# MoBA attention: q transposed by VectorE in 32x32 blocks, its blocks moved by GpSimd and SyncE; matmul operands moved to byte 0 modulo 2048

## The chip, the cores and the metric

The kernel runs on one core of a Trainium2 chip. The metric is the device time of one execution in microseconds; the time before is the median of three runs.

## The reference, cut to what matters

One layer of a hybrid decoder over 256 tokens and width 2048: a normalised h is multiplied by one input projection, whose columns feed 16 heads of width 128 (4 retention, 6 gated DeltaNet, 6 MoBA attention). The concatenated head outputs go through an output projection. The change is in the MoBA heads, which here have one block of 256 keys:

```
mq = rms_norm(to_heads(mq, MOBA_HEADS), q_norm_w)
mk = rms_norm(to_heads(mk, MOBA_HEADS), k_norm_w)
s_own = einsum('bhqd,bhsd->bhqs', qc, own_k) * scale - slopes * dist_own
s_own = where(own_pos <= qpos, s_own, -inf)
o = einsum('bhqs,bhsd->bhqd', softmax(s_own), own_v)
y_moba = from_heads(o_moba) * silu(mz)
```

All arithmetic is in float32. The projections split each operand into a high part (`w_hi`, first half of `hT` or `yT`) and a low part (`w_lo`, second half), and add three products.

## The kernel before

**The stream.** Every projection is one stream of units on TensorE. A unit of the first six heads is a matmul of 512 columns (line 1510, stationary `w_hi`, moving `hT`) and one of 256 (line 1511). From the seventh head on the roles change: the stationary operand is a block of 128 tokens of `hT`, the moving one 512 columns of weights; two units make three matmuls of 512 columns (lines 1532, 1534, 1535), called a triple below. From unit 1024 on the stationary operand is `yT` instead of `hT`: the output projection, 128 triples. A weight tile serves 8 units. SyncE loads it into one of 8 buffers of `w_raw`, ScalarE rounds it to `w_hi` (line 474), VectorE subtracts to get `w_lo` (line 365, a tensor_tensor of 128x1024 with two inputs). Weight tiles are made three tiles ahead.

**The order of the rest.** Each engine has its own written-out program. `stream(u)` on TensorE and `advance(u)` on ScalarE and VectorE emit the projection's work up to unit u; the work of the head pairs is put between at fixed units. The eight pairs are three DeltaNet, two retention and three MoBA; pair p has `base = 128 * (p + 1)` units, and the MoBA pairs are p = 5, 6, 7 (base 768, 896, 1024). `U_MOBA` gives the steps' units after the base: `qtr` 5, `ktr` 26, `score` 34, `pt` 54, `o` 62.

**A MoBA pair before.** ScalarE evacuates the pair's q, k, v, z to `rows` (a part of `raw`, line 501) and squares q and k (line 787). TensorE transposes q in four matmuls of 128x128 (line 1855) at unit base+5, and ScalarE copies the result from PSUM to `qT` (line 790). VectorE sums the squares (line 1368), GpSimd raises the sums to the power -0.5 (line 838), VectorE scales k by it (line 1375), TensorE transposes the scaled k at base+26 (line 1860), ScalarE copies it to `kT` (line 795), and at base+34 TensorE makes the scores from `qT` and `kT` (lines 1867 and 1868). `gate_tanh` and `gate` (lines 619 and 1114) make the output gate between these steps.

**A form of the same work that is already in the kernel.** A retention pair transposes q and k on VectorE (`dve.transpose`, line 1338: each 32x32 block in place). The blocks must still change places. For the first head GpSimd copies them in `move_blocks` (line 904: four rounds of four copies, each 32 partitions x 128 elements, a round waits for the one before); for the second head SyncE issues 16 transfers of 16 KB in `spread_qk` (line 444). `move_blocks` also places the outputs of each pair (`spread_rows`).

**Where tensors lie.** SBUF tensors are placed in the order of their declaration, each rounded up to 32 bytes. In the built program `w_raw`, `w_hi`, `w_lo` and `hT` start at 128 modulo 2048 in each partition (`w_raw` at 16512), and `yT` at 195392, which is 832 modulo 2048. `home` is the same bytes as `yT`, used for other operands before.

Of the kernel before, what the change touches and what calls it, by code (L numbers as in the profile page):

```python
# [25 lines left out]
P = 128  # L26
# [76 lines left out]
TAP_AT = {116: (1, 0), 124: (1, 1), 130: (1, 2), 142: (1, 3), 198: (2, 0), 200: (2, 1), 208: (2, 2), 220: (2, 3),  # L103
          222: (3, 0), 236: (3, 1), U_Y[2] + 7: (4, 0), U_Y[2] + 13: (4, 1), U_CHAIN[0] + 2: (5, 0), U_CHAIN[0] + 6: (5, 1)}
U_RET = {"gate": 8, "s1": 20, "gram": 45, "o": 59, "out": 83}
U_MOBA = {"qtr": 5, "ktr": 26, "score": 34, "pt": 54, "o": 62, "out": 72}


def constants():
# [26 lines left out]
def layer(nc, x, norm_w, w_in, conv_w, a_log, dt_bias, ret_norm_w, gdn_norm_w, q_norm_w, k_norm_w, w_out,  # L136
          table, out):
    ctx = ExitStack()
    with ctx:
# [5 lines left out]
        def S(name):  # L145
            if name not in sems:
                sems[name] = ctx.enter_context(nc.semaphore(name))
            return sems[name]

        w_raw = sb("w_raw", [P, NRAW, TK * 512])  # L150
        w_hi = sb("w_hi", [P, NSPLIT, TK * 512], F32R)
        w_lo = sb("w_lo", [P, NSPLIT, TK * 512], F32R)
        hT = sb("hT", [P, KC, 2, T], F32R)
        cst = sb("cst", [P, K_COLS])
        prow = sb("prow", [R_ROWS, P])
        pcol = sb("pcol", [P, R_ROWS])
# [19 lines left out]
        os_ = sb("os", [P, 2, C, P])  # L176
        on = sb("on", [P, 2, C, P])
        yf = sb("yf", [P, 2, T])
        ab = sb("ab", [P, 16, C, GDN])
        rb = sb("rb", [P, T])  # L180
        wab = sb("wab", [P, KC, QUART])
        bias = sb("bias", [P, 2, GDN])
        sm = sb("sm", [P, 128 + 44 * GDN // 2])

        with nc.sbuf_tensor("home", [P, KC * 2 * T], F32) as home:
            pass
        yT = sb("yT", [P, KC, 2, T], F32R)

        pj = [ctx.enter_context(nc.psum_tensor(f"pj{s}", [P, 512], F32)) for s in range(4)]
        mx_all = ctx.enter_context(nc.psum_tensor("mx", [P, 4, 512], F32))  # L190
# [13 lines left out]
        def turned_qk(h):  # L204

            return (mT[:, 8:12, :], vr[:, :, :])[h]

        def head_qk(h):

# [85 lines left out]
        def in_rows(p):  # L295

            return 2 * (2 * p + 2 - GDN)
# [91 lines left out]
        def _(sp):  # L389
# [48 lines left out]
            def spread_qk(p, j):  # L438

                sp.wait_ge(S("r_turned"), 2 * j + 2)  # L440
                for d in range(4):
                    for q in range(4):
                        a, i = q * QUART, (q ^ d) * QUART
                        sp.dma_start(head_qk(1)[i:i + QUART, :, a:a + QUART], turned_qk(1)[a:a + QUART, :, i:i + QUART]).then_inc(S("r_qk1"), 16)

            SPREAD_AT = {16 * (p + 1) + 10: (p, j) for p, (kind, j) in enumerate(PAIRS) if kind == "ret"}
            for n in range(TILES):
                load(n)
                if n in SPREAD_AT:
                    spread_qk(*SPREAD_AT[n])  # L450
                if n in (0, 1, 3, 5):
                    load_piece(sp, (n + 1) // 2 + 1)
                for i in {11: (0, 1), 12: (2,), 15: (3,), 24: (4, 5), 26: (6, 7)}.get(n - HEADS * TPH, ()):
                    load_x(i)
                if n == NRAW - 1:
                    sp.dma_start(bias[:, 0, :], a_log[0:1, :].broadcast_to([P, GDN])).then_inc(S("bias_in"), 16)
                    sp.dma_start(bias[:, 1, :], dt_bias[0:1, :].broadcast_to([P, GDN])).then_inc(S("bias_in"), 16)
                    sp.dma_start(cst[:, K_FIRST:], table[:, K_FIRST:]).then_inc(S("cst_in"), 16)
# [5 lines left out]
        def _(act):  # L464
# [315 lines left out]
            def mix_moba(p, j, base):  # L780
                U = {k: base + v for k, v in U_MOBA.items()}
                lg = th[:, 0:6 * P].rearrange("p (h c) -> p h c", h=2)
                pr = th[:, 6 * P:12 * P].rearrange("p (h c) -> p h c", h=2)
                advance(base + 1)
                act.wait_ge(S("ev_done"), TOK_EV + in_rows(p))
                for h in range(2):
                    act.activation(sq[:, h], rows[h][:, :, 0:2, :], ACT.Square).then_inc(S("m_sq"), 1)
                advance(U["qtr"] + 2)
                act.wait_ge(S("m_qtr"), j + 1)
                act.activation(qT, mx[3][:, :], ACT.Copy).then_inc(S("m_qT"), 1)  # L790
                gate_tanh(p)
                advance(U["ktr"] + 2)
                act.wait_ge(S("m_ktr"), j + 1)
                act.wait_ge(S("wqk"), 1)
                act.activation(kT, mx[2][:, :], ACT.Copy, scale=sm[:, 23:24]).then_inc(S("m_kT"), 1)
                advance(U["score"] + 2)
                act.wait_ge(S("score"), j + 1)
                for h in range(2):
                    for c in range(C):
                        a, b = (0, P) if c == 0 else (P, 3 * P)  # L800
                        act.activation(lg[:, h, a:b], mx[(0, 3)[h]][:, a:b], ACT.Copy,
                                       scale=sm[:, 64 + 4 * h + 2 * c:65 + 4 * h + 2 * c]).then_inc(S("m_lg"), 1)
                for n in range(4):
                    h, c = n // 2, n % 2
                    a, b = (0, P) if c == 0 else (P, 3 * P)
                    act.wait_ge(S("m_max"), 4 * j + n + 1)
                    act.activation(pr[:, h, a:b], lg[:, h, a:b], ACT.Exp, bias=sm[:, 72 + n:73 + n],
                                   accum_out=sm[:, 76 + n:77 + n]).then_inc(S("m_exp"), 1)
                advance(U["pt"] + 2)
                act.wait_ge(S("pt_psum"), 2 * j + 1)  # L810
                act.activation(kT[:, 0:3 * P], mx[2][:, 0:3 * P], ACT.Copy).then_inc(S("pt_a"), 1)
                advance(U["out"] + 20)
                split_rows(p, Y_BLOCK["moba"] + 2 * j, [0.5])
# [21 lines left out]
        def _(pool):  # L835
# [58 lines left out]

            moved = [0]

            def move_blocks(dst, src, done):

                for d in range(4):
                    if d:  # L900
                        pool.wait_ge(S("moved"), moved[0])
                    for q in range(4):
                        a, i = q * QUART, (q ^ d) * QUART
                        ins = pool.tensor_copy(dst[i:i + QUART, :, a:a + QUART], src[a:a + QUART, :, i:i + QUART])  # L904
                        if d < 3:
                            ins.then_inc(S("moved"), 1)
                            moved[0] += 1
                        else:
                            ins.then_inc(S(done), 1)
# [22 lines left out]
            def mix_moba(p, j, base):  # L932
                pool.wait_ge(S("m_norm"), j + 1)
                power(64, 80, 8).then_inc(S("m_pow"), 1)

            norms(0, 152)
            norms(1, 208)
# [19 lines left out]
        def _(dve):  # L957
# [404 lines left out]
            def mix_moba(p, j, base):  # L1362
                U = {k: base + v for k, v in U_MOBA.items()}
                lg = th[:, 0:6 * P].rearrange("p (h c) -> p h c", h=2)
                advance(base + 2)
                for h in range(2):
                    dve.wait_ge(S("m_sq"), 2 * j + h + 1)
# [120 lines left out]
        def _(pe):  # L1488
# [358 lines left out]
            def mix_moba(p, j, base):  # L1847
                U = {k: base + v for k, v in U_MOBA.items()}
                pr = th[:, 6 * P:12 * P].rearrange("p (h c) -> p h c", h=2)
                pt = [kT, qT]  # L1850
                stream(U["qtr"])
                pe.wait_ge(S("ev_done"), TOK_EV + in_rows(p))
                pe.wait_ge(S("yt_lo"), p - GDN // 2)
                for n in range(4):
                    ins = pe.transpose(mx[3][:, n * P:(n + 1) * P], rows[n // 2][:, n % 2, 0, :], ident)
                ins.then_inc(S("m_qtr"), 1)
                stream(U["ktr"])
                pe.wait_ge(S("kn"), j + 1)
                for n in range(4):
                    ins = pe.transpose(mx[2][:, n * P:(n + 1) * P], vT[:, n // 2, n % 2 * P:(n % 2 + 1) * P], ident)  # L1860
                ins.then_inc(S("m_ktr"), 1)
                stream(U["score"])
                pe.wait_ge(S("m_qT"), j + 1)
                pe.wait_ge(S("m_kT"), j + 1)
                for h in range(2):
                    bank = mx[(0, 3)[h]]
# [54 lines left out]
```

## Time and profile before

| | |
|---|---|
| time, median of 3 runs | 515.37 us (515.11 to 515.82) |
| profiled execution: its time, its span | 515.08 us, 512.9 us |
| TensorE busy | 507.0 us, 99% of the span |
| VectorE, ScalarE, GpSimd busy | 340.6, 277.6, 144.4 us |
| TensorE's share of the chain that ended last | 90% |
| q transposes of the MoBA pairs | 12 matmuls, line 1855 |

The span is what the profiler's records cover; 2.2 us of the execution's time lie around it. A matmul's record is longer than the time until the next one starts, because matmuls overlap in the array, so the times of starts tell what one costs.

### The profile page before, as it was taken

To read this page: it belongs to the slowest core of one execution; us is meant where nothing else is said; L and a number is where in the kernel's file an instruction comes from. 1 tells how busy PE (TensorE), PEld (TensorE's weight loads), DVE (VectorE), ACT (ScalarE), POOL (GpSimd) and SP (SyncE) were. 2 spreads that over 40 slices of the span, in tenths; PEclk is the share of its full clock that TensorE was granted. 3 is DMA by queue.
4 is the path that set the end of the run, shared out by engine and by line. 5 is a ranking of instruction groups with operands and counts; after the bars stand their busy time and mean duration, and the time that the engine had idled before them with its cause. 6 is when DMAs were issued, how large, how long until landed. Compare 5 with 4: busy or idle time off the path is not lost.

```text
span 512.9 us, 8906 instructions
## 1 busy us (share of the span) xinstructions
PE 507.0 (99%) x3454; PEld 425.6 (83%) x3454; DVE 340.6 (66%) x523; ACT 277.6 (54%) x455; POOL 144.4 (28%) x196
## 2 busy tenths in 40 slices
PE   8999999999999999999999999999999999999997
PEld 6888888888888888888888888888888888888885
DVE  5979999989776876564457455655467555646551
ACT  5776665754357676564537354665555456344340
POOL 5764343416131312134054115105010410330000
PEclk9999999999999999999999999999999999999999
DMA  8999646665745465573985696856765547767611
GB/s 278 314 291 251 171 125 165 183 174 152 192 117 135 124 164 146 142 191 70 277 214 140 165 230 166 219 161 179 203 167 164 176 152 226 223 187 227 247 41 41
DMA packets 151532, 92.21 MB, mean 180 GB/s; under 512 B 12515, under 2 KB 140482, under 8 KB 151490
## 3 DMA queue, kind: packets, MB, share of 16 engines
q1 hardware_dynamic: 148000, 89.46, 63.7%
q10 hardware_dynamic: 3490, 2.18, 1.6%
q8 instruction: 27, 0.44, 0.4%
q14 instruction: 15, 0.12, 0.1%
HBM read 89.00 MB, written 2.10 MB: 178 GB/s over the span
## 4 chain that ended last, share of the span: by engine, by line
PE 90%; DVE 5%; SPq 1%; DMA 1%; issue 1%; ACT 0%; ACTq 0%; POOL 0%; DVEq 0%; POOLq 0%
PE pj L1532 20%; PE pj L1535 20%; PE pj L1534 20%; PE pj L1510 11%; PE pj L1511 5%; DVE w_lo L365 2%; DVE big L1043 1%; SPq L422 1%; DMA w_raw<-in_w_in_dram 1%; PE mx L1692 1%; PE mx L1745 1%; PE pj L1588 1%; PE mx L1727 1%; PE pj L1507 1%; PE pj L1605 1%
## 5 line engine op out<-in xcount | busy, mean ns | idle before, releaser
L365 DVE TENSOR_TENSOR w_lo<-w_raw,w_hi 128x1024 fp32r<-128x1024 f32 x160 | 199.9, 1258 | 82.0 <-ACT w_hi L474 81.4
L474 ACT ACTIVATE w_hi<-w_raw 128x1024 fp32r<-128x1024 f32 x158 | 166.4, 1057 | 125.7 <-PE pj L1535 106.8
L1532 PE MATMUL pj<-w_hi,hT 128*128 128x512 f32 x320 | 126.5, 395 | 0.0
L1534 PE MATMUL pj<-w_hi,hT 128*128 128x512 f32 x320 | 126.3, 395 | 0.0
L1535 PE MATMUL pj<-w_lo,hT 128*128 128x512 f32 x320 | 124.8, 390 | 0.0
L1510 PE MATMUL pj<-hT,w_hi 128*128 128x512 f32 x300 | 109.4, 404 | 0.6 <-DVE w_lo L365 0.6
L1511 PE MATMUL pj<-hT,w_lo 128*128 128x256 f32 x300 | 83.8, 279 | 0.0
L1532 PEld LDWEIGHTS pj<-w_hi,hT 128*128 128x128 f32 x320 | 60.1, 188 | 12.2
L1535 PEld LDWEIGHTS pj<-w_lo,hT 128*128 128x128 f32 x320 | 60.1, 188 | 12.1
L1534 PEld LDWEIGHTS pj<-w_hi,hT 128*128 128x128 f32 x320 | 60.2, 188 | 11.5
L1510 PEld LDWEIGHTS pj<-hT,w_hi 128*128 128x128 f32 x300 | 56.3, 188 | 15.3 <-DVE w_lo L365 2.8
L904 POOL COPY mT<-mT 32x128 f32<-32x128 f32 x80 | 38.0, 475 | 78.8 <-DVE mT L1318 74.4
L1511 PEld LDWEIGHTS pj<-hT,w_lo 128*128 128x128 f32 x300 | 56.6, 189 | 0.5
L1532 PE MATMUL pj<-w_hi,yT 128*128 128x512 f32 x128 | 50.8, 397 | 0.0
L1535 PE MATMUL pj<-w_lo,yT 128*128 128x512 f32 x128 | 50.2, 392 | 0.0
L1534 PE MATMUL pj<-w_hi,yT 128*128 128x512 f32 x128 | 49.9, 390 | 0.0
L838 POOL TENSOR_TENSOR sm<-sm,cst 128x4 f32<-128x4 f32 (+2 forms) x12 | 16.2, 1347 | 114.4 <-DVE sm L1370 42.0
L875 POOL TENSOR_TENSOR ev<-ev 128x256 f32<-128x256 f32 x22 | 24.1, 1097 | 76.9 <-ACT ev L489 76.9
L1043 DVE SCALAR_TENSOR_TENSOR big<-raw,pcol,big 128x256 f32<-128x256 f32 x54 | 33.0, 613 | 1.4
L1535 PEld LDWEIGHTS pj<-w_lo,yT 128*128 128x128 f32 x128 | 24.0, 188 | 5.5
L1534 PEld LDWEIGHTS pj<-w_hi,yT 128*128 128x128 f32 x128 | 24.0, 188 | 5.2
L1532 PEld LDWEIGHTS pj<-w_hi,yT 128*128 128x128 f32 x128 | 24.1, 188 | 4.8
(240 smaller groups left out, 531.3 us busy)
## 6 DMA issues: line engine op xcount, KB each, us to landing
w_raw<-in_w_in_dram SPq DMA_DIRECT2D x256, 256.0 KB, 3.5
w_raw<-in_w_out_dram SPq DMA_DIRECT2D x64, 256.0 KB, 3.9
big<-in_x_dram SPq DMA_DIRECT2D x9, 256.0 KB, 4.9
out_dram<-sq ACTq DMA_DIRECT2D x7, 256.0 KB, 5.6
big<-in_x_dram SPq DMA_DIRECT2D x3, 512.0 KB, 7.4
cst<-table_dram SPq DMA_DIRECT2D x1, 682.0 KB, 11.0
kq<-vr SPq DMA_DIRECT2D x32, 16.0 KB, 1.9
big<-in_x_dram SPq DMA_DIRECT2D x2, 128.0 KB, 2.7
```

Of the source, the lines that this page charges most:

```text
L365: eng.tensor_tensor(w_lo[:, n % NSPLIT, :], w_raw[:, n % NRAW, :], w_hi[:, n % NSPLIT, :].bitcast(F32), ALU.subtract).then_inc(S("lo"), 1)
L422: sp.dma_start(dst[:, k:k + UPT // TK], src[:, k:k + UPT // TK]).then_inc(S(f"w_in{n % NRAW}"), 16)
L474: act.activation(w_hi[:, n % NSPLIT, :], w_raw[:, n % NRAW, :], ACT.Copy).then_inc(S("hi_done"), 1)
L838: return pool.tensor_tensor(sm[:, dst:dst + n], sm[:, src:src + n], cst[:, K_POW:K_POW + n], ALU.pow)
L875: pool.tensor_tensor(ev[:, n % 2, 0:T], ev[:, n % 2, 0:T], ev[:, n % 2, T:2 * T], ALU.add).then_inc(S("halves"), 1)
L904: ins = pool.tensor_copy(dst[i:i + QUART, :, a:a + QUART], src[a:a + QUART, :, i:i + QUART])
L1043: ins = dve.scalar_tensor_tensor(dst, raw_of(j, h, i, slice(k, k + T)), tap, dst, ALU.mult, ALU.add)
L1510: pe.matmul(pj[s][:, :], high, hT[:, kc].rearrange("p a t -> p (a t)"), start=first, stop=False)
L1511: ins = pe.matmul(pj[s][:, 0:T], low, hT[:, kc, 0, :], start=False, stop=False)
L1532: ins = pe.matmul(bank[:, :], src[:, kc, 0, tok], hi[:, k, :], start=first, stop=False)
L1534: pe.matmul(bank[:, :], src[:, kc, 1, tok], hi[:, k, :], start=False, stop=False)
L1535: ins = pe.matmul(bank[:, :], src[:, kc, 0, tok], lo[:, k, :], start=False, stop=last)
```

## The change

q of a MoBA pair is no longer transposed by TensorE. VectorE transposes it block by block at unit base+1 into `turned_q` (a part of `mT`), one instruction of 128x256 for each head. GpSimd copies the blocks of rounds 0 and 1 to `queries_of` (the bytes of `qT`), 8 copies for each pair, behind its power and behind both transposes. SyncE sends the blocks of rounds 2 and 3, 8 transfers for each pair, after the load of tile base/8+10. ScalarE's copy to `qT` is gone; its `gate_tanh` is placed at base+7. TensorE's step at base+5 is gone; before the scores, still at base+34, it waits for GpSimd's copies (`m_q0`) and SyncE's transfers (`m_q1`). Its wait for the evacuated rows moves to base+26.

Apart from that the declarations are put in another order: `ab`, `rb`, `bias` and a pad of 64 bytes come first, and `yT` directly behind `hT`. By the same rounding `w_raw` starts at 16512 + 768 + 1024 + 64 + 64 = 18432 = 9 x 2048, and with it `w_hi`, `w_lo`, `hT` and `yT` all start at 0 modulo 2048.

```
-U_MOBA = {"qtr": 5, "ktr": 26, "score": 34, "pt": 54, "o": 62, "out": 72}
+U_MOBA = {"gate": 7, "ktr": 26, "score": 34, "pt": 54, "o": 62, "out": 72}
...
+        ab = sb("ab", [P, 16, C, GDN])
+        rb = sb("rb", [P, T])
+        bias = sb("bias", [P, 2, GDN])
+        sb("pad", [P, QUART // 2])
         w_raw = sb("w_raw", [P, NRAW, TK * 512])
         w_hi = sb("w_hi", [P, NSPLIT, TK * 512], F32R)
         w_lo = sb("w_lo", [P, NSPLIT, TK * 512], F32R)
         hT = sb("hT", [P, KC, 2, T], F32R)
+        with nc.sbuf_tensor("home", [P, KC * 2 * T], F32) as home:
+            pass
+        yT = sb("yT", [P, KC, 2, T], F32R)
...
+        turned_q = mT[:, 8:12, :]
+        queries_of = kq[:, 1].rearrange("p c k t -> p (c k) t")
...
+            def spread_q(p, j):
+
+                sp.wait_ge(S("r_turned"), 2 * RET // 2 + 2 * j + 2)
+                for d in (2, 3):
+                    for q in range(4):
+                        a, i = q * QUART, (q ^ d) * QUART
+                        sp.dma_start(queries_of[i:i + QUART, :, a:a + QUART], turned_q[a:a + QUART, :, i:i + QUART]).then_inc(S("m_q1"), 16)
+
+            SPREAD_Q_AT = {16 * (p + 1) + 10: (p, j) for p, (kind, j) in enumerate(PAIRS) if kind == "moba"}
...
-                advance(U["qtr"] + 2)
-                act.wait_ge(S("m_qtr"), j + 1)
-                act.activation(qT, mx[3][:, :], ACT.Copy).then_inc(S("m_qT"), 1)
+                advance(U["gate"])
                 gate_tanh(p)
...
+            def move_blocks(dst, src, done, rounds=4):
+
+                for d in range(rounds):
...
             def mix_moba(p, j, base):
                 pool.wait_ge(S("m_norm"), j + 1)
                 power(64, 80, 8).then_inc(S("m_pow"), 1)
+                pool.wait_ge(S("m_pow"), j + 1)
+                pool.wait_ge(S("r_turned"), 2 * RET // 2 + 2 * j + 2)
+                move_blocks(queries_of, turned_q, "m_q0", 2)
+                pool.wait_ge(S("m_q0"), 4 * (j + 1))
...
+                advance(base + 1)
+                dve.wait_ge(S("o_psum"), p)
+                for h in range(2):
+                    dve.wait_ge(S("ev_done"), TOK_EV + in_rows(p) - 2 + 2 * h)
+                    dve.transpose(turned_q[:, 2 * h:2 * h + 2, :].rearrange("p c t -> p (c t)"), rows[h][:, :, 0, :]).then_inc(S("r_turned"), 1)
                 advance(base + 2)
...
-                stream(U["qtr"])
+                stream(U["ktr"])
                 pe.wait_ge(S("ev_done"), TOK_EV + in_rows(p))
                 pe.wait_ge(S("yt_lo"), p - GDN // 2)
-                for n in range(4):
-                    ins = pe.transpose(mx[3][:, n * P:(n + 1) * P], rows[n // 2][:, n % 2, 0, :], ident)
-                ins.then_inc(S("m_qtr"), 1)
-                stream(U["ktr"])
                 pe.wait_ge(S("kn"), j + 1)
...
                 stream(U["score"])
-                pe.wait_ge(S("m_qT"), j + 1)
+                pe.wait_ge(S("m_q0"), 4 * (j + 1))
+                pe.wait_ge(S("m_q1"), 16 * 8 * (j + 1))
                 pe.wait_ge(S("m_kT"), j + 1)
```

## Rows read from the trace of the kernel before

**Rows 1.** The page: busy time by engine, granted clock, chain that ended last.

```profile
PE 507.0 (99%) x3454; PEld 425.6 (83%) x3454; DVE 340.6 (66%) x523; ACT 277.6 (54%) x455; POOL 144.4 (28%) x196
...
PEclk9999999999999999999999999999999999999999
...
PE 90%; DVE 5%; SPq 1%; DMA 1%; issue 1%; ACT 0%; ACTq 0%; POOL 0%; DVEq 0%; POOLq 0%
```

**Rows 2.** Timeline of TensorE around the q transposes of pair 5 (start, length).

```profile
322.40 0.39 PE L1532 MATMUL pj<-w_hi,hT 128*128 128x512 f32 x1
322.64 0.60 PE L1855 MATMUL mx<-cst,raw 128*128 128x128 f32 x4
...
323.30 0.40 PE L1535 MATMUL pj<-w_lo,hT 128*128 128x512 f32 x1
```

**Rows 3.** Timeline of TensorE, undisturbed triples: stationary hT, then yT, 16 triples each.

```profile
300.64 0.39 PE L1532 MATMUL pj<-w_hi,hT 128*128 128x512 f32 x1
...
311.52 0.39 PE L1532 MATMUL pj<-w_hi,hT 128*128 128x512 f32 x1
...
470.45 0.39 PE L1532 MATMUL pj<-w_hi,yT 128*128 128x512 f32 x1
...
481.44 0.39 PE L1532 MATMUL pj<-w_hi,yT 128*128 128x512 f32 x1
```

**Rows 4.** Timeline of TensorE, units of lines 1510 and 1511: six units, then five.

```profile
100.95 0.40 PE L1510 MATMUL pj<-hT,w_hi 128*128 128x512 f32 x1
...
103.07 0.40 PE L1510 MATMUL pj<-hT,w_hi 128*128 128x512 f32 x1
...
105.19 0.39 PE L1510 MATMUL pj<-hT,w_hi 128*128 128x512 f32 x1
...
106.92 0.39 PE L1510 MATMUL pj<-hT,w_hi 128*128 128x512 f32 x1
```

**Rows 5.** Lines 904, 1338 and 444 in the retention pairs: ns min/median/max.

```profile
L904 POOL COPY kq<-mT x32: 279/288/1317, 229.0 to 283.7; 32x128 f32<-32x128 f32 x32
...
L1338 DVE STREAM_TRANSPOSE mT<-raw x2: 698/702/705, 228.2 to 274.5; 128x512 f32<-128x512 f32 x2
...
L444 SPq DMA_DIRECT2D kq<-vr x32: 594/601/741, 230.1 to 286.1; - x32
...
DMA to landing us min/median/max: 1.8/1.9/3.1
```

**Rows 6.** Timeline of GpSimd and VectorE in retention pair 4: 16 copies; two copies beside VectorE.

```profile
275.28 8.66 POOL L904 COPY kq<-mT 32x128 f32<-32x128 f32 x16 [6.27 <-DVE mT L1338]
...
276.31 1.67 POOL L904 COPY kq<-mT 32x128 f32<-32x128 f32 x2
276.61 1.23 DVE L365 TENSOR_TENSOR w_lo<-w_raw,w_hi 128x1024 fp32r<-128x1024 f32 x1 [0.24 <-ACT w_hi L474]
277.75 0.78 DVE L1114 SCALAR_TENSOR_TENSOR big<-big,raw 128x512 f32<-128x512 f32 x1
...
278.81 1.29 DVE L365 TENSOR_TENSOR w_lo<-w_raw,w_hi 128x1024 fp32r<-128x1024 f32 x1 [0.28 <-ACT w_hi L474]
```

**Rows 7.** Timeline of VectorE, GpSimd and ScalarE in MoBA pair 5.

```profile
320.56 1.37 ACT L501 ACTIVATE raw<-pj,sm 128x512 f32<-128x512 f32 x2 [0.92 <-PE pj L1535]
323.43 1.28 DVE L1368 TENSOR_REDUCE sm<-sq 128x4 f32<-128x512 f32 x2 [2.53 <-ACT sq L787]
325.00 2.14 POOL L838 TENSOR_TENSOR sm<-sm,cst 128x8 f32<-128x8 f32 x1 [9.69 <-DVE sm L1370]
327.18 0.69 DVE L1375 TENSOR_TENSOR vT<-raw,sm 128x512 f32<-128x512 f32 x1 [0.39 <-POOL sm L838]
327.79 2.35 DVE L365 TENSOR_TENSOR w_lo<-w_raw,w_hi 128x1024 fp32r<-128x1024 f32 x2
...
331.05 1.22 DVE L365 TENSOR_TENSOR w_lo<-w_raw,w_hi 128x1024 fp32r<-128x1024 f32 x1 [0.91 <-ACT w_hi L474]
```

**Rows 8.** Timeline at pair 5's scores: the first weight load.

```profile
333.34 0.42 PEld L1867 LDWEIGHTS mx<-kq 128*128 128x128 f32 x2
```

More of the change, by code:

```diff
@@ L178, in layer @@
         yf = sb("yf", [P, 2, T])
-        ab = sb("ab", [P, 16, C, GDN])
-        rb = sb("rb", [P, T])
         wab = sb("wab", [P, KC, QUART])
-        bias = sb("bias", [P, 2, GDN])
         sm = sb("sm", [P, 128 + 44 * GDN // 2])
-        with nc.sbuf_tensor("home", [P, KC * 2 * T], F32) as home:
-            pass
-        yT = sb("yT", [P, KC, 2, T], F32R)
         pj = [ctx.enter_context(nc.psum_tensor(f"pj{s}", [P, 512], F32)) for s in range(4)]
@@ L450, in _ @@
                     spread_qk(*SPREAD_AT[n])
+                elif n in SPREAD_Q_AT:
+                    spread_q(*SPREAD_Q_AT[n])
                 if n in (0, 1, 3, 5):
@@ L895, in _ @@
             moved = [0]
-            def move_blocks(dst, src, done):
-                for d in range(4):
+            def move_blocks(dst, src, done, rounds=4):
+                for d in range(rounds):
                     if d:
@@ L904, in move_blocks @@
                         ins = pool.tensor_copy(dst[i:i + QUART, :, a:a + QUART], src[a:a + QUART, :, i:i + QUART])
-                        if d < 3:
+                        if d < rounds - 1:
                             ins.then_inc(S("moved"), 1)
```

## Prediction

> **What bounds the kernel now.** I read the page first. TensorE is busy 507.0 of 512.9 us, its clock is granted in full from the first slice to the last, and it is 90% of the chain that ended last [rows 1]. So I ask of each part of the change only whether it takes time out of TensorE's stream or puts a wait into it; the other engines matter where TensorE waits for them. Next I read TensorE's timeline by starts, around the q transposes [rows 2] and in undisturbed stretches [rows 3, 4]. Then I read the form of the same work that is already there, the retention pairs: what a block copy, a block transpose and a block transfer take [rows 5], and how a copy fares beside VectorE [rows 6]. Last come the stretch of pair 5 into which the new work goes [rows 7] and the moment at which the scores need it [rows 8].
>
> **Removed: 12 transposes on TensorE.** From the start of the matmul ahead of them (322.40) to the start of the second one behind them (323.30) pass 0.90 us [rows 2]. Without them it would be two spacings. A spacing is 10.88 us / 48 = 0.2267 us (16 triples from 300.64 to 311.52 [rows 3]), two are 0.45 us. So a pair's transposes cost 0.45 us, the restart of the stream included, and three pairs 1.34 us. This is on the path.
>
> **Removed: ScalarE's copy; moved: its gate.** ScalarE is no part of the chain here, and it gets shorter. I cost this at nothing. TensorE's wait for the evacuated rows moves 21 units later, and at base+5 it had cost nothing: the transposes start 0.24 us behind the matmul before them [rows 2].
>
> **Added on VectorE: two block transposes a pair.** 128x512 takes 0.70 us [rows 5]; for 128x256 the bounds are half of that and all of it, and I take 0.4 us, near the half, since the elements are halved. VectorE stands idle for 2.53 us before the reduce of 323.43, because it waits for ScalarE's squares [rows 7]. The first transpose can run at about 321, the second behind the evacuation that ends at 320.56 + 1.37 = 321.93, so it ends at 322.3 to 322.7, ahead of 323.43. Behind the new waits in VectorE's queue stands only that reduce, which waits longer for ScalarE. If this cover were gone, k would be scaled up to 0.8 us later, at about 328.7, with its transposes due at 330.4 before: still no wait for TensorE.
>
> **Added on SyncE: 8 transfers a pair.** An issue takes 0.60 us, at most 0.74. They start at 322.5; at the longest each, the last is issued at 322.5 + 7 x 0.74 = 327.7 and lands at most 3.1 us later [rows 5], at 330.8. The scores need it at 332.9 (below), so 2.1 us are to spare. Queued behind are weight loads, from tile base/8+11 on, which is rounded at unit base+64, some 64 x 0.34 = 22 us after the base; SyncE is held for 8 x 0.60 = 4.8 us, half of what it is in a retention pair. Cost nothing; without this cover a load would be as much as 4.8 us late.
>
> **Added on GpSimd: 8 copies a pair, the part that decides.** A copy alone takes 0.29 us, at most 1.32 [rows 5]. The long ones are those beside a VectorE instruction that reads two SBUF inputs. Of the two copies that begin at 276.31 the first takes its 0.29 us; the second starts at about 276.67, just behind the start of a subtraction (276.61 to 277.84), and ends at 276.31 + 1.67 = 277.98, 0.14 us behind it and 0.23 us behind the start of the next such instruction (277.75). A later subtraction with a copy running takes 1.29 us instead of 1.23 [rows 6]. So I count: a copy that starts in such an instruction ends 0.15 us after it, one copy gets in between two that follow each other, and one that has started first runs through while the subtraction takes 0.06 us more.
>
> Pair 5 by this rule, with 0.06 us between copies. GpSimd's power ends at 327.14; VectorE's scaling of k starts at 327.18, ahead of the first copy, and is followed by two subtractions up to 330.14 and one at 331.05 [rows 7]. That one waits for ScalarE's rounding, which waits for TensorE, and TensorE is now 0.45 us early, so it starts at 330.60; the two copies let in delay the two subtractions to about 330.30. Copy 1 ends at 328.02, copy 2 at 329.2, copy 3 at 330.45, copy 4 runs from 330.51 to 330.80, 0.09 us ahead of the subtraction, which now ends at 331.89. Copy 5 ends at 332.04, and copies 6 to 8 take three times 0.35 us: 333.08.
>
> The scores' first weight load starts at 333.34 [rows 8], now 0.45 us earlier: 332.89. TensorE learns of the last copy some 0.03 us after its end (VectorE started 327.18 behind the power's 327.14 [rows 7]), at 333.11. It waits 0.2 us, with everything behind it, in each of three pairs: 0.6 us back. Bounds: if copy 4 loses its 0.09 us race it ends at 332.04, copy 8 at 333.43, and the wait is 0.57 us a pair, 1.7 in all. At the mean that a retention pair gives (16 copies in 8.66 us, 0.54 us each [rows 6]), 8 copies would end at 327.2 + 4.3 = 331.5 and there would be no wait: 0. I take 0.6, because the 4.4 us of two-input work in this stretch are known and the retention mean holds less of it.
>
> **Moved: the operands.** Triples with `hT` stationary take 0.680 us, with `yT` 10.99/16 = 0.687 us [rows 3]. The moving operand, the shapes and the clock are the same; what differs is the stationary tensor, and that it starts at 832 modulo 2048 where all the others start at 128. The longer spacing holds steadily through the stretch. In the changed kernel `yT` stands to the weights as `hT` does. If place is the reason, 128 triples gain 128 x 0.0069 = 0.88 us. For the `hT` stages 128 becomes 0, but they keep their places relative to each other. No row shows an operand at 0, so the price is open both ways: I take nothing. Bounds: from a loss of the same 0.0069 us in each of 320 triples (2.2 us) to a gain that takes all units of the first heads to their better spacing: these take 2.12/6 = 0.353 us in one stretch and 1.73/5 = 0.346 in another, with the same operands [rows 4]. With 300 units about half in each, a gain or a loss of 300 x 0.0035 = 1.05 us.
>
> The Trainium skill's page "SBUF — State Buffer" (the note on cachelines under Door 1) says that what pays is crossing a 16-byte line. 128, 832 and 0 are all multiples of 16, so by it the move is worth nothing and the sum below would be 0.9 us higher; the 0.007 us a triple that these rows show would then have another cause.
>
> **The sum.** -1.34 + 0.6 - 0.88 = -1.62 us. On the profiled execution's own 515.08 us that gives 513.5; it lies 0.06% below the median of the runs, 515.37, from which I get **513.7 us**.
>
> **Rivals.** The measurement tells about 0.2% (1.03 us) from no change, so faster is below 514.3 and slower above 516.4.
>
> The place of `yT` is worth nothing: -1.34 + 0.6 gives 514.6. For it: the output projection's tiles come with other transfers than the heads', and those could disturb as well. Against it: the spacing is steady and the same over tens of triples, as no passing traffic would make it. Chance 0.17.
>
> GpSimd loses the race for copy 4: -1.34 + 1.7 - 0.88 gives 514.9. For it: the margin is 0.09 us. Chance 0.14.
>
> GpSimd is done in time, because less stands in its way than I count: 513.1. Chance 0.10.
>
> Place gains beyond `yT`, from the first heads' units: 513.7 - 1.05 = 512.7. Chance 0.07. The skill's page "TensorE: Matmul & The Clock Gate", section "Back-to-back issue gap", gives 216 ns for 512 columns at full clock, where the rows here show 227. In rows: at 2.4 GHz 512 columns need 213 ns, and if the surplus of 13.3 ns came from the place and went, some 1,700 matmuls of 512 columns would give back 22.9 us: 491 us. Against it: `hT` at 128 and `yT` at 832 differ by 2 ns a matmul, not by 13. Chance 0.02.
>
> The other side: operands at byte 0 meet each other worse than at 128, since both are read at once from like places. It decides at the `hT` stages: +2.2 us there and +1.05 us for the first heads' units put it at 513.7 + 3.2 = 516.9, slower. It comes out slower from a loss of 2.7 us on, 2 ns for each of the 1,300 matmuls of 512 columns that aren't the output projection's. For it: the same instructions take two spacings in one kernel [rows 4], so something of this size exists. Against it: their relation does not change. Chance 0.10.
>
> **How the numbers follow.** My forecast, 0.40: gain by `yT` and a short wait. Faster is the forecast, the case of GpSimd in time and the two gains by place: 0.59. Same is the other two: 0.31. Slower is 0.10. The range from 512.4 to 515.6 us holds the first four cases whole, 0.81, and most of the case at 512.7; it leaves out the loss and the large gain.
>
> **What the profile would show.** The 12 matmuls of line 1855's kind gone, and no gap of 0.9 us at base+5. A triple with `yT` at 0.680 us. TensorE idle before the scores of each MoBA pair by about 0.2 us, released by GpSimd's copy and not by a transfer. The eighth copy 5.9 us behind the power's end. The prediction is wrong if the triples of either stage change to another length than 0.680, if the wait is near 0 or above 0.5 us, or if a transfer ends it.

## The result, and the profile after

The changed kernel takes 511.79 us (median of 6 runs, 511.29 to 511.99), the kernel before in the same session 515.15 us (514.79 to 515.82): a ratio of 0.9932, 95% interval 0.9919 to 0.9945. It is 3.36 us faster, where I had forecast 1.6 us, and it lies 0.6 us below my range. The profiled execution took 511.29 us with a span of 509.5 us, against 515.08 and 512.9 before.

The page after, in the parts that answer to [rows 1]: busy time, granted clock, the chain that ended last, and the costliest group of the first heads' units with its idle time.

```profile
PE 504.4 (99%) x3442; PEld 424.6 (83%) x3442; DVE 342.9 (67%) x529; ACT 275.5 (54%) x452; POOL 162.3 (32%) x220
...
PEclk9999999999999999999999999999999999999999
...
PE 99%; POOL 0%; DVE 0%; DVEq 0%; issue 0%; POOLq 0%
...
L1532 PE MATMUL pj<-hT,w_hi 128*128 128x512 f32 x300 | 109.3, 404 | 0.0
```

The same group on the page before:

```profile
L1510 PE MATMUL pj<-hT,w_hi 128*128 128x512 f32 x300 | 109.4, 404 | 0.6 <-DVE w_lo L365 0.6
```

Twelve matmuls have gone, as the change says. But the chain tells of something else too: TensorE's share went from 90% to 99%, and VectorE, SyncE and the transfers have dropped out of it. The 0.6 us that TensorE stood idle for `w_lo` in the first heads has gone as well. The change says nothing of that.

**Where the time went.** Three matmuls cut TensorE's time into parts: the first of the four of `cst,vT` near 36 us (A), the first of `cst,ab` near 59 us (B), and the last of the kernel (C). Timeline of TensorE, first the kernel before, then the changed one (start, length):

```profile
36.47 0.51 PE L1663 MATMUL mx<-cst,vT 128*128 128x12 f32 x4
...
59.58 0.60 PE L1681 MATMUL mx<-cst,ab 128*128 128x128 f32 x4
...
508.68 0.40 PE L1535 MATMUL pj<-w_lo,yT 128*128 128x512 f32 x1
```

```profile
36.60 0.51 PE L1685 MATMUL mx<-cst,vT 128*128 128x12 f32 x4
...
58.61 0.60 PE L1703 MATMUL mx<-cst,ab 128*128 128x128 f32 x4
...
505.34 0.39 PE L1557 MATMUL pj<-w_lo,yT 128*128 128x512 f32 x1
```

From A to B: 23.11 us before, 22.01 after. From B to C: 449.10 and 446.73. So of the 3.34 us at C, 0.97 had been gained by 59 us, long before the first MoBA pair, whose scores come at 332 us, and 2.37 after it. My sum speaks only of the second part.

**The q transposes** of line 1855 are gone, and nothing stands in their place at base+5: seven triples follow each other there, evenly spaced (4.76 / 7 = 0.680 us):

```profile
317.75 0.39 PE L1554 MATMUL pj<-w_hi,hT 128*128 128x512 f32 x1
...
322.51 0.39 PE L1554 MATMUL pj<-w_hi,hT 128*128 128x512 f32 x1
```

**The triples with `yT`**, against the last two of [rows 3]: 16 of them in 10.88 us, 0.680 us each.

```profile
468.17 0.39 PE L1554 MATMUL pj<-w_hi,yT 128*128 128x512 f32 x1
...
479.05 0.39 PE L1554 MATMUL pj<-w_hi,yT 128*128 128x512 f32 x1
```

**GpSimd, VectorE and SyncE in pair 5**, against [rows 7]: the block transposes, the power, the scaling of k with the subtractions behind it, the eight copies in one row, and the eight transfers.

```profile
319.56 0.44 DVE L1386 STREAM_TRANSPOSE mT<-raw 128x256 f32<-128x256 f32 x1
320.71 0.45 DVE L1386 STREAM_TRANSPOSE mT<-raw 128x256 f32<-128x256 f32 x1 [0.71 <-ACT raw L516]
...
325.78 0.69 DVE L1397 TENSOR_TENSOR vT<-raw,sm 128x512 f32<-128x512 f32 x1 [0.39 <-POOL sm L851]
326.39 2.54 DVE L369 TENSOR_TENSOR w_lo<-w_raw,w_hi 128x1024 fp32r<-128x1024 f32 x2
329.30 1.23 DVE L369 TENSOR_TENSOR w_lo<-w_raw,w_hi 128x1024 fp32r<-128x1024 f32 x1 [0.38 <-ACT w_hi L489]
```

```profile
323.74 2.01 POOL L851 TENSOR_TENSOR sm<-sm,cst 128x8 f32<-128x8 f32 x1 [9.68 <-DVE sm L1392]
325.81 5.91 POOL L917 COPY kq<-mT 32x128 f32<-32x128 f32 x8
```

```profile
321.18 6.06 SPq L456 DMA_DIRECT2D kq<-mT  x8
```

**The scores of pair 5**, weight loads and then matmuls, and the row of the waits (us in total, times, longest):

```profile
331.76 0.30 PEld L1886 LDWEIGHTS mx<-kq 128*128 128x128 f32 x2 [0.21 <-POOL kq L917]
```

```profile
331.59 0.39 PE L1557 MATMUL pj<-w_lo,hT 128*128 128x512 f32 x1
331.81 0.44 PE L1886 MATMUL mx<-kq 128*128 128x128 f32 x2
...
332.99 0.58 PE L1554 MATMUL pj<-w_hi,hT 128*128 128x512 f32 x1
```

```profile
PEld mx L1886 <- POOL kq L917: 0.6, 3, 0.2
```

The forecast of the wait was right: three waits of 0.2 us, ended by GpSimd's copies. And still the first score matmul starts 0.22 us behind the matmul before it, which is a plain spacing. What was late is the weight load, and it has some room to be late in. The next part measures how much.

### The profile page after: what moved, and what is told of

It reads as the page before. It is cut to its first block, busy times and chain, and to the rows that moved or that the text cites. A ratio compares the mean times of both kernels' runs of the same rounds, so it can differ in the third digit from the quotient of the medians.

```text
span 509.5 us, 8939 instructions
## 1 busy us (share of the span) xinstructions
PE 504.4 (99%) x3442; PEld 424.6 (83%) x3442; DVE 342.9 (67%) x529; ACT 275.5 (54%) x452; POOL 162.3 (32%) x220
## 4 chain that ended last, share of the span: by engine, by line
PE 99%; POOL 0%; DVE 0%; DVEq 0%; issue 0%; POOLq 0%
PE pj L1554 20%; PE pj L1557 20%; PE pj L1556 20%; PE pj L1532 14%; PE pj L1533 7%; PE pj L1610 3%; PE pj L1619 1%; PE mx L1714 1%; PE pj L1529 1%; PE mx L1581 1%; PE mx L1749 1%; PE mx L1767 1%; PE pj L1627 1%; PE mx L1825 1%; PE mx L1887 1%; PE pj L1528 1%
## 5 line engine op out<-in xcount | busy, mean ns | idle before, releaser
L917 POOL COPY mT<-mT 32x128 f32<-32x128 f32 x80 | 40.4, 506 | 60.1 <-issue 45.7
L917 POOL COPY kq<-mT 32x128 f32<-32x128 f32 x56 | 32.0, 571 | 11.2 <-DVE mT L1355 8.0
L1556 PEld LDWEIGHTS pj<-w_hi,yT 128*128 128x128 f32 x128 | 24.0, 188 | 4.9
```

The costliest lines, as they stand in the source:

```text
L1556: pe.matmul(bank[:, :], src[:, kc, 1, tok], hi[:, k, :], start=False, stop=False)
```

## The experiments

In the tables A, B and C are the starts of the three matmuls above, in each kernel's profiled execution.

### Each half alone

`q_only` is the changed kernel with the old order of the declarations, `place_only` the kernel before with the new one.

```diff
 # q_only, against the changed kernel
-        ab = sb("ab", [P, 16, C, GDN])
-        rb = sb("rb", [P, T])
-        bias = sb("bias", [P, 2, GDN])
-        sb("pad", [P, QUART // 2])
         w_raw = sb("w_raw", [P, NRAW, TK * 512])
...
+        ab = sb("ab", [P, 16, C, GDN])
+        rb = sb("rb", [P, T])
         wab = sb("wab", [P, KC, QUART])
+        bias = sb("bias", [P, 2, GDN])
         sm = sb("sm", [P, 128 + 44 * GDN // 2])
+        with nc.sbuf_tensor("home", [P, KC * 2 * T], F32) as home:
+            pass
+        yT = sb("yT", [P, KC, 2, T], F32R)
```

> The new path of q alone, with the declarations in the old order (w_raw, w_hi, w_lo, hT at byte 128 modulo 2048, yT at 832). By the trace of the changed kernel the transposes' time was 0.45 to 0.54 us a pair and the wait before the scores cost only 0.06 of its 0.2 us, so my theory expects -1.3 us: ratio 0.9975. By the step of the prediction (a wait of 0.2 us costs 0.2 us) it would be -0.75 us: 0.9985. If everything that the prediction missed came from q, it would be -2.5 us: 0.995. The yT triples must take 0.687 us again.

> The new order of declarations alone (all operands at byte 0 modulo 2048), q transposed by TensorE as before. My theory: 0.86 us from the yT triples (0.680 instead of 0.687 us) and some 1 us from the first 60 us, where transfers into w_raw land sooner and TensorE no longer waits for w_lo: -1.9 us, ratio 0.996. The rival, that the 1 us of the first 60 us is chance between executions: -0.9 us, ratio 0.998, and the wait for w_lo between 50 and 60 us comes back in the profile.

| | time, us | ratio to before (95%) | A | B | C | A to B | B to C |
|---|---|---|---|---|---|---|---|
| before | | | 36.47 | 59.58 | 508.68 | 23.11 | 449.10 |
| changed | 511.79 | 0.9932 (0.9919 to 0.9945) | 36.60 | 58.61 | 505.34 | 22.01 | 446.73 |
| `q_only` | 513.02 | 0.9968 (0.9957 to 0.9979) | 36.35 | 59.39 | 506.91 | 23.04 | 447.52 |
| `place_only` | 513.26 | 0.9970 (0.9959 to 0.9982) | 36.80 | 58.82 | 506.83 | 22.02 | 448.01 |

The halves add up: 0.9968 x 0.9970 = 0.9938, beside 0.9932. The placing alone brings 1.55 us by its ratio, where the prediction gave it 0.88, and the early gain (A to B) goes with it and not with q. The next experiments take both halves apart.

### Where the early gain comes from

One theory: `w_raw` lies at a multiple of 256 bytes, and transfers into it are faster for that. The rival: the order of the declarations as such, or the place of the matmul's operands. `all_at_128` and `all_at_256` move everything of the changed kernel by 128 or 256 bytes; `raw_at_128` moves `w_raw` behind `yT`. Its pad also moves `cst`, `big` and all that is declared behind them by 128 bytes; the weights, `hT` and `yT` stay at 0.

```diff
-        sb("pad", [P, QUART // 2])
+        sb("pad", [P, QUART // 2 + QUART])          # all_at_128; 2 * QUART in all_at_256
```

```diff
-        w_raw = sb("w_raw", [P, NRAW, TK * 512])    # raw_at_128
...
         yT = sb("yT", [P, KC, 2, T], F32R)
+        sb("pad2", [P, 32])
+        w_raw = sb("w_raw", [P, NRAW, TK * 512])
```

> The changed kernel with a pad 128 bytes longer: w_raw, w_hi, w_lo, hT and yT all at 128 modulo 2048, their places to each other as in the changed kernel. If the yT triples depend on how yT lies to the weights, or on 128-byte lines, they stay at 0.680 us; if only byte 0 does it, they go to 0.687 us (0.86 us). If transfers into w_raw are faster because it starts at a multiple of 256 bytes, that gain (some 1 us, first 60 us) is lost here: ratio to before 0.9955 instead of 0.9932; if not, 0.9932.

> The changed kernel with all operands at 256 modulo 2048 instead of 0. If what counts is the multiple of 256 bytes for w_raw and the equal place of stationary and moving operand, it is as fast as the changed kernel: 0.9932, packets 27 ns, triples 0.680 us. If a multiple of 2048 is needed, it falls back to the time of all at 128: 0.9956.

> The changed kernel with w_raw alone at 128 modulo 256 (declared behind yT); w_hi, w_lo, hT and yT stay at 0 modulo 2048. My theory of the first 60 us: transfers that do not start on a multiple of 256 bytes take longer (512-byte packets 31 to 33 ns instead of 27 in the first 40 us, as in the kernels with w_raw at 128), ScalarE gets its tiles later, and TensorE is later by 0.4 to 1.0 us from the 54th us on: ratio to before 0.9945 to 0.9955, yT triples 0.680 us. The rival, that the first 60 us hang on the order of declarations or on the operands' place: as the changed kernel, 0.9932.

Four more runs compare the two theories. `before_at_256` is the kernel before with one line of padding, which takes `w_raw`, `w_hi`, `w_lo` and `hT` from 128 to 0 modulo 256 and keeps their distance to `yT`; `before_at_384` is its control.

```diff
+        sb("pad", [P, 32])                          # before_at_256; 64 in before_at_384
         w_raw = sb("w_raw", [P, NRAW, TK * 512])
```

> The kernel before, with 128 bytes of padding ahead of w_raw: w_raw, w_hi, w_lo and hT go from 128 to 0 modulo 256, and so do the tensors behind them that are filled by transfers; the difference between yT and the weights stays 704, the order of declarations and all work stay as before. If transfers into tensors at a multiple of 256 are what takes 0.7 to 1.1 us out of the first 60 us: 514.0 to 514.5 us, ratio 0.998, 512 B packets of the first 40 us near 28 ns instead of 32, no wait of the triples for w_lo at 51 and 58 us, yT triples at 0.687. If it is the new order of the declarations: no change, ratio 1.000, the two waits still there, packets whichever.

> The control of the run above: 256 bytes of padding instead of 128, so w_raw lies at 128 modulo 256 again. By either theory no change against the kernel before, ratio 1.000 within 0.1%, packets near 32 ns, the two waits at 51 and 58 us there. If it gains as the run above does, neither theory holds and any shift of the tensors does it.

> The changed kernel with w_raw alone at 128 modulo 256, a second time and beside the changed kernel itself. If the transfers' place is the cause of the early gain: slower than the changed kernel by 0.7 to 1.1 us in the median, and in its profiled execution too, ahead of 60 us. If the order of the declarations is the cause: level with it within 0.3 us.

> The changed kernel again, to be set beside the other three on this chip: ratio 0.9932 as before by either theory, start of the stretch behind the first 37 us as in its first profile.

| | `w_raw` mod 256 | time, us | ratio (95%) | A | B | C | A to B | B to C |
|---|---|---|---|---|---|---|---|---|
| `all_at_128` | 128 | 512.52 | 0.9956 (0.9943 to 0.9968) | 37.12 | 59.25 | 506.10 | 22.13 | 446.85 |
| `all_at_256` | 0 | 511.57 | 0.9941 (0.9928 to 0.9953) | 36.81 | 58.84 | 505.62 | 22.03 | 446.78 |
| `raw_at_128` | 128 | 512.34 | 0.9946 (0.9932 to 0.9959) | 38.68 | 60.70 | 507.51 | 22.02 | 446.81 |
| `raw_at_128_again` | 128 | 512.57 | 0.9949 (0.9937 to 0.9962) | 36.99 | 59.43 | 506.13 | 22.44 | 446.70 |
| `after_again` | 0 | 511.93 | 0.9934 (0.9921 to 0.9946) | 37.01 | 59.02 | 506.02 | 22.01 | 447.00 |
| `before_at_256` | 0 | 513.81 | 0.9976 (0.9967 to 0.9986) | 36.51 | 58.52 | 507.60 | 22.01 | 449.08 |
| `before_at_384` | 128 | 514.84 | 1.0000 (0.9991 to 1.0009) | 36.58 | 59.60 | 508.49 | 23.02 | 448.89 |

128 bytes of padding in the kernel before gain 1.25 us (515.06 to 513.81), a little more than the 0.6 to 1.1 us that I expected, and by the profile all of it ahead of B (1.06 us at B, 1.08 at C); 256 bytes gain nothing. The order of the declarations is the old one in both, so the rival falls. From B to C `before_at_256` takes what before takes, 449.08 beside 449.10: where the matmuls' operands lie modulo 256 is worth nothing, and what the first heads gained isn't reading but the arrival of the weights.

It is `w_raw` and not another tensor that transfers fill. `y_at_128` (next section) moves all that is declared behind `yT` by 128 bytes and leaves `w_raw` at 0, and its B is 58.42, the earliest of all.

The view of the transfers shows what the place does, here over the first 40 us (queue: packets, MB, share of 16 engines' time; then the weight loads with their median time to landing). Before, `before_at_256`, `before_at_384`:

```profile
q1 hardware_dynamic: 15149, 11.47, 99.6%
...
w_raw<-in_w_in_dram SPq DMA_DIRECT2D x37, 256.0 KB, 5.4
```

```profile
q1 hardware_dynamic: 16664, 12.22, 96.4%
...
w_raw<-in_w_in_dram SPq DMA_DIRECT2D x38, 256.0 KB, 5.0
```

```profile
q1 hardware_dynamic: 15054, 11.42, 99.5%
...
w_raw<-in_w_in_dram SPq DMA_DIRECT2D x36, 256.0 KB, 5.6
```

Over 40 us and 16 engines a packet of the first takes 640 us x 0.996 / 15149 = 42.1 ns, of the second 37.0, of the third 42.3: 14% more at 128. The packets have several sizes; by bytes (the MB of these lines) it is 10%, and for the packets of 512 bytes alone the three traces give 31.9, 28.1 and 32.1 ns on average. The queue is busy for 96% and more in all three, so a longer packet is time until the weights are there. From 100 to 500 us, where it is busy for 60 to 62%, the same averages are 30.7, 30.1 and 31.0 ns, and B to C doesn't change. The Trainium skill's page "DMA: Bandwidth & Descriptors", section "How a descriptor splits into AXI transactions", says that each transaction of a read must start at a multiple of 256 bytes, and that when a descriptor starts elsewhere, the bytes fetched ahead of its start still cost beats. In these runs it is the written side that moved, and there 128 modulo 256 costs and 0 doesn't; why the write costs more, no run here shows.

From there a chain leads to TensorE. ScalarE's roundings near 30 us in the kernel before, then in `before_at_256`:

```profile
28.56 1.06 ACT L474 ACTIVATE w_hi<-w_raw 128x1024 fp32r<-128x1024 f32 x1 [0.52 <-DMA w_raw<-in_w_in_dram]
30.35 1.06 ACT L474 ACTIVATE w_hi<-w_raw 128x1024 fp32r<-128x1024 f32 x1 [0.73 <-DMA w_raw<-in_w_in_dram]
32.13 1.06 ACT L474 ACTIVATE w_hi<-w_raw 128x1024 fp32r<-128x1024 f32 x1 [0.72 <-DMA w_raw<-in_w_in_dram]
```

```profile
27.96 2.95 ACT L475 ACTIVATE w_hi<-w_raw 128x1024 fp32r<-128x1024 f32 x3
```

VectorE's first work on `ev`, which ScalarE evacuates behind these, in the two kernels:

```profile
33.78 0.42 DVE L1023 TENSOR_TENSOR ev<-ev 128x256 f32<-128x256 f32 x1 [0.97 <-ACT ev L489]
```

```profile
32.76 0.42 DVE L1024 TENSOR_TENSOR ev<-ev 128x256 f32<-128x256 f32 x1
```

VectorE is then 1.02 us late, and the windows view gives it 23.30 us of work in the 24 us from 36 to 60, so it can hardly catch up. It is late with `w_lo` twice, and TensorE waits. The timeline of TensorE before, with the matmul ahead of each wait and the one behind it; in `before_at_256` and in the changed kernel no matmul from 37 to 60 us waits for `w_lo`:

```profile
51.21 0.40 PE L1507 MATMUL pj<-hT,w_hi 128*128 128x512 f32 x1
51.93 0.50 PE L1510 MATMUL pj<-hT,w_hi 128*128 128x512 f32 x1 [0.33 <-DVE w_lo L365]
52.27 0.28 PE L1511 MATMUL pj<-hT,w_lo 128*128 128x256 f32 x1
...
58.12 0.39 PE L1507 MATMUL pj<-hT,w_hi 128*128 128x512 f32 x1
58.77 0.50 PE L1510 MATMUL pj<-hT,w_hi 128*128 128x512 f32 x1 [0.26 <-DVE w_lo L365]
59.10 0.28 PE L1511 MATMUL pj<-hT,w_lo 128*128 128x256 f32 x1
```

The idle time of the rows is 0.59 us, but the starts tell more: 0.72 and 0.34 us pass around the first wait and 0.65 and 0.33 around the second, where an undisturbed matmul of 512 columns takes 0.23. That is 1.12 us too much, and so the whole of what A to B lost (1.10).

In the changed kernel the effect is smaller. From A to B `raw_at_128_again` loses 0.43 us, `all_at_128` 0.12 and the first `raw_at_128` nothing. The profiled execution of the last says little: at 513.43 us it is 1.1 us above its kernel's median, and it was 2 us late before 10 us had passed (TensorE's second group of `cst,big` starts at 10.04 us, in the changed kernel at 8.10). It kept that delay up to A (38.68, where the kernels with `w_raw` at 0 have 36.40 to 37.25) and to B, and ScalarE no longer waited for weights. Its four roundings, then those of the changed kernel:

```profile
29.18 4.02 ACT L490 ACTIVATE w_hi<-w_raw 128x1024 fp32r<-128x1024 f32 x4
```

```profile
27.09 3.91 ACT L489 ACTIVATE w_hi<-w_raw 128x1024 fp32r<-128x1024 f32 x4
```

B is 59.25 to 60.70 in the six kernels with `w_raw` at 128 modulo 256 (mean 59.66, without that execution 59.45), and 58.42 to 59.27 in the twelve at 0 (mean 58.81). By time `raw_at_128_again` is 0.64 us slower than `after_again` beside it, between what the two theories had it do (0.7 to 1.1, and 0.3 at most); the three timings at 128 have ratios of 0.9946 to 0.9956 and the three at 0 of 0.9932 to 0.9941, and their intervals overlap. That it is there is shown by `before_at_256` and its control, whose intervals don't; how much of the changed kernel's 3.36 us it is stays between 0.3 and 1.25 us by time.

### What `yT` has to do with it

The triples of the output projection went from 0.687 to 0.680 us. Is it `yT`'s own place, or its distance to the weights, the other operand? These kernels leave the weights and `hT` of the changed kernel at 0 and put `pad2` ahead of `yT`: 208, 176, 128, 32 or 16 floats.

```diff
+        sb("pad2", [P, 208])
         with nc.sbuf_tensor("home", [P, KC * 2 * T], F32) as home:
             pass
         yT = sb("yT", [P, KC, 2, T], F32R)
```

> The changed kernel with yT alone at 832 modulo 2048, all else at 0. My theory: the yT triples go back to 0.687 us, the first 60 us stay as in the changed kernel: 0.86 us slower than the changed kernel, ratio to before 0.9950. The rival, that the longer triples come from the traffic of the output projection or another tensor's place: they stay at 0.680 us, ratio 0.9932.

> The changed kernel with yT at 704 modulo 2048 and the weights at 0: the difference is that of the kernel before (832 and 128). If the difference between stationary and moving operand sets the spacing, the yT triples take 0.687 us, as before; if the place of yT itself does (it was 832 in both kernels that were slow), another length.

> The changed kernel with yT at 64, the weights at 0. A difference of 704 gave 0.687 us and one of 832 gave 0.700 us a triple. If it is the offset within 128 bytes that counts (704 is 5.5 lines, 832 is 6.5), 64 gives 0.687 to 0.700; if the whole difference within 2048 counts, a small one may well stay at 0.680.

> The changed kernel with yT at 128, the weights at 0. If only the offset within 128 bytes counts, the yT triples take 0.680 us; if every difference between the operands costs, they are longer.

> The changed kernel with yT at 512, the weights at 0. The four blocks of 512 bytes of a 2048-byte stretch only change places by this, so if what counts is the offset within 512 bytes, the yT triples take 0.680 us; if the difference within 2048 counts, they are longer.

| | `yT` minus weights, mod 2048 | 16 triples, us | a triple, us | B to C | time, us |
|---|---|---|---|---|---|
| before, `q_only`, `before_at_384` | 704 | 10.99 | 0.687 | | |
| `y_at_704` | 704 | 10.99 | 0.687 | 447.71 | 512.14 |
| changed, `all_at_128`, `place_only` | 0 | 10.88 | 0.680 | 446.73 (changed) | 511.79 (changed) |
| `y_at_512` | 512 | 10.88 | 0.680 | 447.27 | 512.47 |
| `y_at_128` | 128 | 11.15 | 0.697 | 448.92 | 513.31 |
| `y_at_64` | 64 | 11.20 | 0.700 | 449.55 | 514.74 |
| `y_at_832` | 832 | 11.20 | 0.700 | 449.70 | 514.15, ratio 0.9989 (0.9980 to 0.9998) |

The rows for `y_at_704`, then for `y_at_832`, both from TensorE's timeline:

```profile
468.67 0.39 PE L1555 MATMUL pj<-w_hi,yT 128*128 128x512 f32 x1
...
479.66 0.39 PE L1555 MATMUL pj<-w_hi,yT 128*128 128x512 f32 x1
```

```profile
468.51 0.40 PE L1555 MATMUL pj<-w_hi,yT 128*128 128x512 f32 x1
...
479.71 0.40 PE L1555 MATMUL pj<-w_hi,yT 128*128 128x512 f32 x1
```

It is the distance. With `yT` at 832 and the weights at 128 a triple takes 0.687 us; at the same 832 with the weights at 0 it takes 0.700, where I had expected 0.687 and a ratio of 0.9950; and the old distance of 704, from other places, brings the old 0.687 back. A distance of 0 or 512 is best. These two may be one case: a stationary block is 512 bytes long, so the blocks of `yT` lie at 0, 512, 1024 and 1536 from its start, and moving it by 512 only changes which block has which distance. Had the change moved the weights to 0 and left `yT` at 832, it would have lost most of what it gains (0.9989). The four single runs have no interval; the spacings hardly need one: 16 triples took 10.99 us in all five kernels with a distance of 704, and 10.88 in all ten with 0 or 512.

The times of single executions are not as steady. `y_at_512` takes 0.54 us more from B to C than the changed kernel, with the same triples. It loses that ahead of the scores of the first MoBA pair: at B it is 0.66 us late, at pair 5's first score matmul 1.19 (333.00 beside 331.81), and at C 1.20.

The forecast set the Trainium skill's page "SBUF — State Buffer" and its 16-byte lines against this term. All the distances here are multiples of 16, and they differ by up to 0.020 us a triple; so the rule doesn't cover this effect.

### What a late weight load costs

`score_36` puts the scores two units later, so that the copies are done. `three_rounds` gives GpSimd 12 copies and SyncE only 4 transfers, so that the wait is long.

```diff
-U_MOBA = {"gate": 7, "ktr": 26, "score": 34, ...
+U_MOBA = {"gate": 7, "ktr": 26, "score": 36, ...
```

```diff
-                move_blocks(queries_of, turned_q, "m_q0", 2)
+                move_blocks(queries_of, turned_q, "m_q0", 3)
...
-                for d in (2, 3):
+                for d in (3,):
...
-                pe.wait_ge(S("m_q1"), 16 * 8 * (j + 1))
+                pe.wait_ge(S("m_q1"), 16 * 4 * (j + 1))
```

> The changed kernel with the scores at unit 36 instead of 34, 0.7 us later, when the copies are done: TensorE's weight load for the scores no longer waits. By the trace of the changed kernel the wait of 0.17 to 0.2 us costs TensorE 0.06 us a pair, so the end comes 0.1 to 0.2 us earlier. By the step of the prediction it would be 0.6 us.

> The changed kernel with GpSimd copying three rounds (12 copies a pair) and SyncE sending one: the last copy is 1.4 to 2.7 us later, so the weight load waits 1.6 to 2.9 us. If a wait costs all but the first 0.11 us, each pair loses 1.4 to 2.7 us against the changed kernel, 4 to 8 us in all; if waits of this kind were cheap for another reason, much less.

The waits of `three_rounds`:

```profile
PEld mx L1886 <- POOL kq L917: 4.8, 3, 1.6
...
PE mx L1886 <- POOL kq L917: 3.5, 3, 1.2
```

The cleanest measure is the time from one pair's first score matmul to the next pair's: it holds one pair's transposes and one wait, and nothing of the start or the end.

| | pair 5 | pair 6 | pair 7 | from pair to pair | wait of the weight load |
|---|---|---|---|---|---|
| before | 333.57 | 381.42 | 429.36 | 47.85, 47.94 | none |
| `place_only` | 332.48 | 380.33 | 428.18 | 47.85, 47.85 | none |
| changed | 331.81 | 379.23 | 426.65 | 47.42, 47.42 | 0.2 |
| `score_36` | 333.01 | 380.40 | 427.79 | 47.39, 47.39 | none |
| `three_rounds` | 333.61 | 382.43 | 431.25 | 48.82, 48.82 | 1.6 |

Without a wait a pair is 0.46 us shorter than before. The wait of 0.2 us gives back 0.03 us of it, the wait of 1.6 us gives back 1.43. So some 0.17 us of a late weight load cost nothing here. In four more kernels with the short wait and the triples at 0.680 us (`after_again`, `all_at_128`, `all_at_256`, `raw_at_128`) the pairs are 47.42 to 47.45 us apart. The 12 copies of `three_rounds` ended 7.28 us behind their start, where 8 took 5.91 us: four more took 1.37 us, 0.34 us each, as I had counted the undisturbed ones. `score_36` took 511.69 us in its one run (515.18 before beside it), 0.1 us below the median of the changed kernel, as three waits at 0.03 us would have it; a single run can't tell that from nothing. `three_rounds` took 515.94 us: four more copies a pair on GpSimd would have lost all of the gain.

## Why the forecast was 1.9 us too high

Of the 1.9 us, 0.2 lie in the start: the kernel before took 515.15 us in the median of six runs, and I had set out from 515.37. The rest is the gain, 3.36 instead of 1.62 us.

**Removed transposes: right.** Forecast 0.45 us a pair and 1.34 in all; measured 0.46 and 1.38.

**The wait: right in place and length, wrong in price.** The step that failed is "It waits 0.2 us, with everything behind it, in each of three pairs: 0.6 us back". The waits came as worked out: eighth copy 5.97 us behind the power's end (forecast 5.9), 0.21 us, ended by the copy. But the load of weights that waits runs beside the matmul before it, and 0.2 us late it still came about in time. The term is 0.1 us, not 0.6. My rival "GpSimd is done in time" had the right price with the wrong reason.

**`yT`: right.** Forecast 0.88 us; 128 x 0.0069 measured. The reason I gave, that in the changed kernel `yT` stands to the weights as `hT` does, is the one that the runs bear out. The rival by which place is worth nothing is out.

**The other operands: the step that failed by most.** "No row shows an operand at 0, so the price is open both ways: I take nothing". The runs showed 1.0 to 1.25 us in the kernel before. I costed the place of a tensor only as that of something a matmul reads. `w_raw` isn't read by TensorE at all; it is written by transfers, and that is where its place pays: 0.97 us at B between the two profiled executions of before and changed, and 1.25 us by the time of `before_at_256`. The rows that call for it were in the profile of before: a chain that is 5% VectorE and 1% transfers [rows 1], the 0.6 us of idle time in the group of line 1510, and ScalarE's three waits for `w_raw`. I read "99% busy" as "nothing to gain ahead of the MoBA pairs". My case of a gain in the first heads' units has nearly the right size (1.05 us) and the wrong cause: it wanted shorter spacings, and from B to C the padded kernel shows none. The cases by which byte 0 is worse (516.9) or takes away all surplus (491) are out by `place_only`, whose operands lie at 0: the triples with `hT` take 0.680 us there as before.

**VectorE, SyncE, ScalarE: right to cost them at nothing.** The block transposes took 0.44 and 0.45 us (forecast 0.4). Of the issues the median was right, my bound of 0.74 us wasn't: one took 1.46 us, and the eight of pair 5 took 6.06 / 8 = 0.76 us each on average. The last was still issued by 327.2 us, and no transfer ended a wait:

```profile
L456 SPq DMA_DIRECT2D kq<-mT x24: 597/601/1455, 321.2 to 420.5; - x24
```

**The sum, with what was measured:** -1.38 + 0.1 - 0.88 - 1.0 = -3.2 us, beside -3.36 by time and -3.34 at C. From B to C this explains 2.16 of 2.37 us; the rest, 0.2 us, is no more than the changed kernel differs from itself there in two executions (446.73 and 447.00), and I give it no cause. The term of 1.0 is the least certain, since the changed kernel itself lost only 0.64 us by time when `w_raw` went back to 128.

## What to carry to other kernels

Ask of each tensor that moves not only who reads it but who fills it: where the queue is full, try a start at a multiple of 256 bytes for the buffer; one line of padding ahead of the first declaration tests that. Matmul operands are placed by their distance to each other, so try both together. And before a wait is priced, look whether it holds the matmul or only its weight load, which may come somewhat late for nothing.

## What the runs showed of the hardware that I had not expected

- Packets of the first 40 us, most of them into `w_raw`, took 14% longer with `w_raw` at 128 modulo 256 bytes than at 0 (42.1 to 42.3 ns on average, against 37.0, with the queue busy for 96% and more); at 256 modulo 2048 (`all_at_256`, `before_at_256`) it is as good as at 0.
- The spacing of fp32 matmuls of 512 columns depends on the distance between stationary and moving operand: 0.680 us for three at 0 or 512 bytes, 0.687 at 704, 0.697 at 128, 0.700 at 64 and 832. Why these distances and no others stays open; only these six were measured.
- A weight load 0.2 us late cost 0.03 us, one 1.6 us late cost 1.43 us.
